# Convolution-to-recurrence seam of a hybrid encoder layer: load order, slot order and the place of three small jobs

## The edit

The reset row gets memory of its own and is loaded before the convolution. The w_in loads of GpSimd go behind halo(1). The gain and w_out loads go into the third pass of SyncE's loop. The scaling of w_out goes from GpSimd to ScalarE, three heads in its last conv slot, the fourth in front of h_slot(-7). In slots before -1, q and f come first, on TensorE, ScalarE and in GSEQ. The state outputs come one to two slots earlier. The transposes of the sample part become one step with a place for each channel, and their evictions go into slot -1.

```
@@ memory; SyncE
-        rstP = at(48128, "rstP", [128, 512], F32)
+        rstP = at(92160, "rstP", [128, 512], F32)
...
             e.dma_start(out=cbB[:], in_=cb_d.partition_broadcast(128)).then_inc(l_ch, 16)
+            e.dma_start(out=rstP[:], in_=rst64_d).then_inc(l_rst, 16)
@@ in the loop over b, under "if b == 2":
                     xg_load(0)
-            gain(NBATT, n_xattn)
-            w.wait_ge(t_x1[4], 32)
-            w.wait_ge(t_x1[3], 16)
-            for h in range(3):
-                e.dma_start(out=xr[h], in_=w_out[512 + h * 128:640 + h * 128, :]).then_inc(l_wog[h], 16)
+                    gain(NBATT, n_xattn)
+                    w.wait_ge(t_x1[4], 32)
+                    w.wait_ge(t_x1[3], 16)
+                    for h in range(3):
+                        e.dma_start(out=xr[h], in_=w_out[512 + h * 128:640 + h * 128, :]).then_inc(l_wog[h], 16)
             w.wait_ge(s_cg, 16)
             xg_load(1)
-            w.wait_ge(s_cg, 20)
-            e.dma_start(out=rstP[:], in_=rst64_d).then_inc(l_rst, 16)
@@ GpSimd
+            rstds(NBMIX, 8, 14)
+            halo(1)
             w.wait_ge(t_x1[0], 16)
             win_load(0, 0)
             win_load(1, 0)
-            rstds(NBMIX, 8, 12)
             w.wait_ge(t_x1[1], 16)
             w.wait_ge(s_xn, NBMIX + 8)
             win_load(2, 1)
             win_load(3, 1)
-            rstds(NBMIX, 12, 14)
-            halo(1)
...
-            for h in range(4):
-                w.wait_ge(l_wog[h % 3], 16 * (h // 3 + 1))
-                e.tensor_scalar(out=wout[:, 4 + h, :], in0=xr[h % 3], scalar1=gn[:, h:h + 1], scalar2=None, op0=ALU.mult).then_inc(s_wog, 1)
@@ u == -2
-                    w.wait_ge(s_yT, 20)
+                    w.wait_ge(s_yT, 17)
@@ GSEQ (the same in h_slot of TensorE and of ScalarE)
+            if u_ < -1:
+                GSEQ += [("q", u_ + 7), ("f", u_ + 7)]
             if 0 <= u_ + 3 <= 16:
                 GSEQ += [("v", u_ + 3)]
...
-            if 0 <= u_ + 7 <= 16:
+            if u_ >= -1 and u_ + 7 <= 16:
                 GSEQ += [("q", u_ + 7), ("f", u_ + 7)]
@@ TensorE
+            def y_T_sample():
+                w.wait_ge(s_yh, 20)
+                w.wait_ge(s_ymc, 16)
+                for cc in range(4):
+                    for p in range(4):
+                        mm = e.transpose(out=B7b[:, (4 * cc + p) * 16:(4 * cc + p + 1) * 16],
+                                         in_=yh[0:16, p, cc * 128:(cc + 1) * 128], identity=idb[0:16, 0:16])
+                mm.then_inc(s_yT, 1)
...
             conv_unit(3, 0)
             conv_unit(3, 1)
+            conv_out(0)
             y_T(2, 0)
             y_T(2, 1)
             h_slot(-6)
             conv_unit(3, 2)
             conv_unit(3, 3)
+            conv_out(1)
             y_T(2, 2)
             y_T(2, 3)
             h_slot(-5)
             conv_unit(4, 0)
             conv_unit(4, 1)
+            conv_out(2)
             h_slot(-4)
+            conv_unit(4, 2)
+            conv_unit(4, 3)
             y_T(3, 0)
             y_T(3, 1)
-            conv_unit(4, 2)
-            conv_unit(4, 3)
-            conv_out(0)
             h_slot(-3)
             y_T(3, 2)
             y_T(3, 3)
-            conv_out(1)
             h_slot(-2)
-            for cc in range(4):
-                y_T(4, cc)
-            conv_out(2)
+            y_T_sample()
@@ ScalarE
+            def wout_scale(h):
+                w.wait_ge(l_sm, 64)
+                w.wait_ge(t_x1[2], 16)
+                w.wait_ge(s_xn, NBMIX + 12)
+                w.wait_ge(l_wog[h % 3], 16 * (h // 3 + 1))
+                e.activation(out=wout[:, 4 + h, :], in_=xr[h % 3], func=AF.Copy, scale=gn[:, h:h + 1]).then_inc(s_wog, 1)
@@ in conv_slot(b), after ymc_out
+                    if b == 4 and cc < 3:
+                        wout_scale(cc)
@@ in h_slot, after the copy of v
+                if u == -1:
+                    for cc in range(4):
+                        ymc_out(4, cc)
...
             conv_slot(4)
+            wout_scale(3)
             h_slot(-7)
+            cvo_copy(0)
             ymc_out(2, 0)
             ymc_out(2, 1)
             h_slot(-6)
+            cvo_copy(1)
             ymc_out(2, 2)
             ymc_out(2, 3)
             h_slot(-5)
+            cvo_copy(2)
             h_slot(-4)
             ymc_out(3, 0)
             ymc_out(3, 1)
-            cvo_copy(0)
             h_slot(-3)
             ymc_out(3, 2)
             ymc_out(3, 3)
-            cvo_copy(1)
             h_slot(-2)
-            for cc in range(4):
-                ymc_out(4, cc)
-            cvo_copy(2)
```

More of the change, by code:

```diff
@@ L675, in pool @@
             ln_root(2, 128)
-            w.wait_ge(l_sm, 64)
-            for h in range(4):
-                w.wait_ge(l_wog[h % 3], 16 * (h // 3 + 1))
-                e.tensor_scalar(out=wout[:, 4 + h, :], in0=xr[h % 3], scalar1=gn[:, h:h + 1], scalar2=None, op0=ALU.mult).then_inc(s_wog, 1)
             def egl_copy(i):
@@ L914, in y_T @@
                 z = 4 * b + cc
-                rows = 128 if b < 4 else 16
                 w.wait_ge(s_yh, 4 * b + 4)
@@ L921, in y_T @@
                 for p in range(4):
-                    mm = e.transpose(out=YB(z)[:, p * 128:p * 128 + rows],
-                                     in_=yh[0:rows, p, cc * 128:(cc + 1) * 128], identity=idb[0:rows, 0:rows])
+                    mm = e.transpose(out=YB(z)[:, p * 128:p * 128 + 128],
+                                     in_=yh[:, p, cc * 128:(cc + 1) * 128], identity=idb[:])
+                mm.then_inc(s_yT, 1)
[6 more added lines that the diff above has]
+                                         in_=yh[0:16, p, cc * 128:(cc + 1) * 128], identity=idb[0:16, 0:16])
                 mm.then_inc(s_yT, 1)
@@ L1160, in h_slot @@
                 tile = 0 <= t <= 16
+                if u < -1:
+                    h_head("q", 0, i)
+                    h_head("f", 1, i)
                 if tile:
@@ L1182, in h_slot @@
                     h_state(t, 1)
-                if i <= 16:
+                if u >= -1 and i <= 16:
                     h_head("q", 0, i)
@@ L1494, in ymc_out @@
                 z = 4 * b + cc
-                w.wait_ge(s_yT, z + 1)
+                w.wait_ge(s_yT, min(z, 16) + 1)
                 w.wait_ge(l_sm, 64)
                 c0 = 512 * b
-                src = YB(z)[:, 0:512].rearrange("p (f n) -> p f n", f=4)
+                src = (YB(z)[:, 0:512] if b < 4 else B7b[:, 64 * cc:64 * cc + 64]).rearrange("p (f n) -> p f n", f=4)
                 if b < 4:
@@ L1503, in ymc_out @@
                     dst = ymc[:, cc, 2048:2112].rearrange("p (s n f) -> p f n s", s=2, f=4)
-                    src = src[:, :, 0:16].rearrange("p f (n s) -> p f n s", s=2)
+                    src = src.rearrange("p f (n s) -> p f n s", s=2)
                 e.activation(out=dst, in_=src,
                              func=AF.Silu, bias=clb[:, cc:cc + 1], scale=clg[:, cc:cc + 1]).then_inc(s_ymc, 1)
+            def wout_scale(h):
[4 more added lines that the diff above has]
+                e.activation(out=wout[:, 4 + h, :], in_=xr[h % 3], func=AF.Copy, scale=gn[:, h:h + 1]).then_inc(s_wog, 1)
             def conv_slot(b):
@@ L1540, in o_squares, with q_gate, f_log, f_exps @@
                 a.then_inc(s_osq, 1)
+            def q_gate(i7):
+                n = hn(i7)
+                qb = GBANK[GPOS[("q", i7)] % 3]
+                w.wait_ge(s_grp, made("q", i7))
+                w.wait_ge(s_qd, i7 - 1)
+                e.activation(out=qs[i7 % 2][:, 0:n], in_=qb[:, 0:n], func=AF.Silu).then_inc(s_qs, 1)
+            def f_log(i7):
+                n = hn(i7)
+                fb = GBANK[GPOS[("f", i7)] % 3]
+                w.wait_ge(s_grp, made("f", i7))
+                w.wait_ge(s_kd, i7 - 1)
+                e.activation(out=fgt[i7 % 2][:, 0:n], in_=fb[:, 0:n], func=AF.Tanh, scale=0.5).then_inc(s_tf, 1)
+                w.wait_ge(s_f, i7 + 1)
+                e.activation(out=gc[i7 % 2][:, 0:n], in_=fgt[i7 % 2][:, 0:n], func=AF.Ln).then_inc(s_lf, 1)
+            def f_exps(i6):
+                n = hn(i6)
+                w.wait_ge(s_gc, i6 + 1)
+                w.wait_ge(s_egl, i6)
+                w.wait_ge(s_qd, i6)
+                e.activation(out=eg[:, 0:n], in_=gc[i6 % 2][:, 0:n], func=AF.Exp).then_inc(s_eg, 1)
+                w.wait_ge(s_eg, i6 + 1)
+                e.activation(out=gc[i6 % 2][:, 0:n], in_=gc[i6 % 2][:, 0:n], func=AF.Exp, scale=-1.0).then_inc(s_egn, 1)
             def h_slot(u):
@@ L1545, in h_slot @@
                 a = u - 13
+                if u < -1:
+                    q_gate(i7)
+                    f_log(i7)
+                    if i6 >= 0:
+                        f_exps(i6)
                 if u >= 0:
@@ L1586, in h_slot @@
                     exps(a + 1, 1)
[L1587 to L1592, removed]
+                if u >= -1 and i7 <= 16:
+                    q_gate(i7)
                 if 0 <= t <= 15:
@@ L1595, in h_slot @@
```

(5 more changed lines are left out.)

## What the kernel has to compute

```
x += 1/2 * SwiGLU_1(RMSNorm(x))
z  = RMSNorm(x) @ W_in            # conv value, conv gate, q, f, v, g: 512 columns each
conv:  u = val * sigmoid(gate); causal depthwise conv, width 31; LayerNorm; swish     (512 ch)
hgrn:  f = lb + (1-lb) sigmoid(z_f); q = silu(z_q);  k = 1-f;  chunks of 64 frames:
       g_cum = cumsum(log f) in the chunk; q*exp(g_cum), k*exp(-g_cum)
       o_t = S_t^T q_t ; per-head RMSNorm(o, g_norm) * silu(z_g)                     (4 heads)
x += concat(conv, hgrn) @ W_out
x += MemCrossAttn(RMSNorm(x));  x += 1/2 * SwiGLU_2(RMSNorm(x));  final RMSNorm
```

## The kernel as it stood

| what | value |
|---|---|
| time, median of 3 (lowest, highest) | 1574.17 us (1571.27, 1596.57) |
| the profiled execution: its own time; span of its slowest core | 1574.87 us; 1573.3 us |
| spans of its 8 cores | 1560.2 to 1573.3 us |
| busy: TensorE, VectorE, ScalarE, GpSimd | 93%, 52%, 35%, 12% |
| TensorE busy in 590 to 610, 660 to 700, 700 to 740, 780 to 820 us | 13.57 of 20, 33.71 of 40, 28.35 of 40, 38.99 of 40 us |
| granted clock in the same four | 0.83, 0.96, 0.83, 1.00 |

### Its profile

How to read it: one execution, slowest core, us unless ns; L and a number is a source line. 1 busy time by engine, 2 the same in 40 slices (tenths; PEclk the granted TensorE clock), 3 DMA queues, 4 the chain that set the end, 5 groups by cost and what they waited for, 6 DMA issues and landing times.

```text
span 1573.3 us, 26380 instructions; the slowest of 8 cores (1560.2 to 1573.3 us)
## 1 busy us (share of the span) xinstructions
PE 1470.1 (93%) x9046; PEld 771.8 (49%) x9188; DVE 817.1 (52%) x1298; ACT 550.3 (35%) x1067; POOL 196.5 (12%) x315
## 2 busy tenths in 40 slices
PE   4999999999999988896999899998999999999996
PEld 3554554644454545662444444554554545444543
DVE  2554333344355665553677677774543434444457
ACT  3521212222112343266777674665311111111133
POOL 2411001000000021030111212113100000000012
PEclk9999999999999999998999999999999999999999
DMA  9955145683431296343232325665041200450014
GB/s 196 218 81 88 27 76 82 118 141 67 75 47 62 108 181 132 93 138 124 95 115 84 139 108 141 115 95 81 1 68 27 28 14 5 77 81 1 1 57 165
DMA packets 92113, 139.58 MB, mean 89 GB/s; under 512 B 15931, under 2 KB 65979, under 8 KB 90705
## 3 DMA queue, kind: packets, MB, share of 16 engines
q0 software_dynamic: 53488, 56.77, 25.1%
q1 hardware_dynamic: 38497, 81.12, 15.3%
HBM read 155.27 MB, written 37.15 MB: 122 GB/s over the span
## 4 chain that ended last, share of the span: by engine, by line
PE 81%; issue 4%; DVE 4%; ACT 3%; DMA 3%; SPq 2%; POOL 1%; DVEq 0%; ACTq 0%; POOLq 0%
PE ps_ta L847 9%; PE ps_tb L847 9%; PE ps_tc L864 9%; PE ps_td L864 9%; PE ps_tg L896 6%; PE ps_tf L896 6%; PE ps_te L896 6%; PE ps_tT L764 2%; PE ps_tc L1267 2%; SPq L447 1%; PE ps_ta L1047 1%; DMA sb_wu_f<-w1u 1%; PE ps_tc L1061 1%; PE ps_tb L1061 1%; PE ps_tc L1047 1%
## 5 line engine op out<-in xcount | busy, mean ns | idle before, releaser
L1426 ACT ACTIVATE sb_sg_f<-ps_ta 128x512 f32<-128x512 f32 (+2 forms) x110 | 57.4, 522 | 449.8 <-PE ps_ta L847 444.7
L1764 DVE TENSOR_TENSOR sb_hT_f<-sb_sg_f,ps_td 128x512 bf16<-128x512 f32 (+2 forms) x110 | 65.3, 594 | 235.9 <-PE ps_td L864 231.7
L1764 DVE TENSOR_TENSOR sb_hT_f<-sb_sg_f,ps_tc 128x512 bf16<-128x512 f32 (+2 forms) x110 | 65.3, 594 | 220.0 <-PE ps_tc L864 203.0
L864 PE MATMUL ps_tc<-sb_xnT_f,sb_wu_f 128*128 128x512 bf16 (+2 forms) x859 | 171.9, 342 | 1.0 <-DVE sb_hT_f L1764 0.8
L847 PE MATMUL ps_ta<-sb_xnT_f,sb_wg_f 128*128 128x512 bf16 (+2 forms) x847 | 168.9, 340 | 3.1 <-ACT sb_xnT_f L1372 1.4
L847 PE MATMUL ps_tb<-sb_xnT_f,sb_wg_f 128*128 128x512 bf16 (+2 forms) x849 | 170.3, 340 | 0.8
L864 PE MATMUL ps_td<-sb_xnT_f,sb_wu_f 128*128 128x512 bf16 (+2 forms) x849 | 170.1, 340 | 0.8
L1426 ACT ACTIVATE sb_sg_f<-ps_tb 128x512 f32<-128x512 f32 (+2 forms) x110 | 57.3, 521 | 189.8 <-PE ps_tb L847 189.6
L896 PE MATMUL ps_tg<-sb_wd_f,sb_hT_f 128*128 128x512 bf16 x460 | 120.5, 379 | 2.4 <-DVE sb_xres L1805 1.7
L896 PE MATMUL ps_te<-sb_wd_f,sb_hT_f 128*128 128x512 bf16 x459 | 120.2, 379 | 1.2 <-DVE sb_xres L1805 0.7
L896 PE MATMUL ps_tf<-sb_wd_f,sb_hT_f 128*128 128x512 bf16 x459 | 119.9, 379 | 1.4 <-DVE sb_xres L1805 0.5
(11 more groups left out here) (325 smaller groups left out, 1954.6 us busy)
## 6 DMA issues: line engine op xcount, KB each, us to landing
sb_xres<-x_in SPq DMA_DIRECT2D x16, 512.0 KB, 10.6
sb_xres<-x1d SPq DMA_DIRECT2D x16, 512.0 KB, 3.3
y_out<-sb_yb SPq DMA_DIRECT2D x16, 512.0 KB, 2.7
x2d<-sb_xres SPq DMA_DIRECT2D x14, 512.0 KB, 2.8
x1d<-sb_xres SPq DMA_DIRECT2D x3, 2048.0 KB, 7.6
sb_wd_f<-w1d POOLq DMA_DIRECT2D x5, 1024.0 KB, 19.3
sb_wd_f<-w2d POOLq DMA_DIRECT2D x5, 1024.0 KB, 8.8
sb_wg_f<-w1g POOLq DMA_DIRECT2D x4, 1024.0 KB, 16.7
```

The source lines that it names most:

```text
L864: mm = e.matmul(pu[u % 2][:, 0:n], lhsT=wus[s][:, k, fi * 128:(fi + 1) * 128], rhs=xnT[b][:, k, :], start=(k == 0), stop=(k == KC - 1))
L1426: e.activation(out=sg[u % 2][:, 0:n], in_=pg[u % 2][:, 0:n], func=AF.Silu).then_inc(s_sg, 1)
L1764: e.tensor_tensor(out=hT[i % 2][:, fi, 0:n], in0=sg[u % 2][:, 0:n], in1=pu[u % 2][:, 0:n], op=ALU.mult).then_inc(s_h, 1)
```

## Expected

The prediction took TensorE (93% busy) to bound the kernel. Its terms, -7 us for the w_in loads, +6 for the fourth scaling and -7 for slot order and transposes, summed to -8 us: 1566 us, range 1553 to 1580.

## Measured

Slower: a run takes 1.2% more time than it did.

| | before | after |
|---|---|---|
| executions, median (lowest to highest) | 6: 1573.47 us (1571.27 to 1596.57) | 6: 1593.55 us (1588.73 to 1751.52) |
| ratio after to before, 95% interval | | 1.0115 [1.0099, 1.0132] |
| profiled execution: its time; span of its slowest core | 1574.87 us; 1573.3 us | 1588.9 us; 1587.4 us |
| spans of its 8 cores | 1560.2 to 1573.3 us | 1551.1 to 1587.4 us |

The account below looks back on a forecast made before the run.

Parts of the forecast that it names:

- The change acts only on the stretch between the convolution and the steady recurrence: Whole kernel: only some 570 to 740 us are affected, where TensorE waits for transfers and for ScalarE.
- The w_in loads behind the halo copy: Start of the conv units: TensorE's 6.4 us idle for ubuf and its slow first matmuls go, gaining 6 to 8 us.
- The reset row's wait of 7.4 us: First scan, in the second place: the scan loses its 7.4 us wait for rstP.
- The fourth scaling of w_out on ScalarE: Ahead of the first recurrence slot: its row lands near 682, head 0's gate starts near 683, costing about 6 us.
- The slot order and the sample transposes: Recurrence slots: waits of 6.45 us for evictions and 2.42 us behind vtm go; 6 to 8 us back, ScalarE's chain remains.
- Sum: Whole kernel: -7 + 6 - 7 = -8 us, giving 1566 us; nothing follows that could give it back.
- Strongest way to the other side: Second slot: held ScalarE holds VectorE's conv evictions, TensorE stops 8 us or more, restarts at low clock, loads collide: 1584 us.

## Afterwards

### Why the prediction was right in the seam and wrong in the time

The prediction was 1566 us, from 1553 to 1580; the measured time was 1593.55 us, ratio 1.0115 [1.0099, 1.0132]. The main cause of that outcome is no part of the seam, the stretch that the change acts on. In the profiled execution two neighbouring cores ran the first feed-forward stage, from about 55 to 215 us, at a granted clock of 0.81, while the other six had 1.00. They reached the convolution at 578 us and the others at 550 to 556 us, 22 to 28 us earlier, and the kernel's time is that of its slowest core. From the convolution to the end the two slow cores took no longer than the rest (1009.3 and 1005.5 us, the others 1000.7 to 1009.2), and all eight together took 6.7 us less than in the kernel before (1006.3 against 1013.0 us, means). All six executions of the first measurement had at least one pair of cores at a low clock; in the same executions the cores without it took 1561.1 us. Measured again, in 11 executions (the second measurement), the unaltered changed kernel took 1568.95 us, ratio 0.9959 [0.9942, 0.9976], and the nine executions without the low clock took 1564.6 to 1572.3 us.

That the changed kernel does not have to run at the low clock is shown, and so is that other kernels have it too. The kernel before had it in 11 of 37 executions, the changed kernel in 2 of its 11 in the second measurement, the loads of w_in alone in 5 of 14, the reset row alone in 2 of 10, the changed kernel with the loads put back in none of 10, with the fourth scaling later in 1 of 4. That the change has no part in how often, or how, the clock falls is not shown. Why the first six of the changed kernel all had it stays open. Four of them had the light form, one pair or two and 1588.7 to 1595.6 us. On the chip of the part-by-part experiments that form came in 2 of 19 executions of the kernel before, in 1 of 4 with the loads alone and in none of 24 with the other three edits; on the chip of the second measurement it came in none of 39, of any kernel. Which chip the first measurement ran on is not known, so a trait of that chip cannot be told from chance. Only the profiled execution shows where in the kernel the clock fell.

The Trainium skill bears on this: "TensorE: Matmul & The Clock Gate", Part 1 (The HAM clock gate), describes a peak-current limiter that takes a die to 13/16 of the clock (81.2%) once three of its cores run dense matmuls. The size agrees with the 0.81 here. Its extent and its regularity do not: two cores of the die had 0.81 and the other two 1.00 under the same load, and 65 of the 92 executions listed core by core, with four dense cores on each die, had no core below 0.98 on average. The measurement decides: here it is an event of some executions, on a pair or on a die.

Step by step:

- "The change acts only on the stretch between the convolution and the steady recurrence" held for the instructions: the first edited one, the load of the reset row, was issued at 583.0 us in the slowest core, 368 us after its low clock had ended. The step that failed is what was built on it, that the rest of each core's span stays as in the profile of before, and so that the sum of the seam gives the time. In its place the runs showed a first stage that, without any edit to it, took 22 to 28 us longer on two cores. The range of 13 to 14 us to either side had no room for that.
- The w_in loads behind the halo copy, forecast to gain 6 to 8 us: 5.5 and 4.9 us in two measurements of this part alone, about 3.9 us when taken out of the changed kernel. The wait of 5.9 us (median of the cores; 6.4 in the slowest) ahead of the first conv unit went, but in some cores stops of up to 3.6 us that nothing in the profile ends appeared in the conv units behind the later loads; what they are stays open. The forecast was somewhat too large. It also said that these loads are needed 60 us after their issue at 578.6 us; the first matmul on them ran at 659.3 us, 80 us later, which leaves the argument as it is.
- The reset row's wait of 7.4 us had no term of its own in the sum. With that row alone moved, cores without the low clock gained 0.4 us, which is within the error. Right.
- The fourth scaling of w_out on ScalarE, forecast to cost 6 us, since ScalarE would stand until about 683 us: it stood 19.3 us in the core shown, and the scaling ran at 667 to 675 us in the six cores at full clock, since the row landed earlier than estimated. TensorE waited 7.9 to 10.6 us behind it in these cores. Putting the scaling behind the first slot and two evictions gave about 5.0 us. The mechanism was right. That 6 and 5 lie so close is in part luck: by that move the first scan came 10 to 13 us earlier, and only some 5 us of it reached the end.
- The slot order and the sample transposes, forecast at 6 to 8 us: what is left of the whole is -6.3 us (mean span of the cores without the low clock, 1561.4 against 1567.7) + 4.9 (loads) - 5.0 (scaling) + 0.4 (reset row) = -6.0 us, or -7.0 with 3.9 for the loads. It is a remainder over two chips and was not run alone. The traces agree with it: the wait of 6.45 us for the evictions is gone and the one of 2.42 us behind the copy of v (vtm) is down to 0.6 to 0.8, while a new wait of 2.6 us for ScalarE's chain (kdT) came up, as the forecast had said that this chain would hold back a part.
- Sum: -8 us forecast. Cores without the low clock gained 6.3 us on average, and the slowest core, where no clock was low, 6.7 us (1574.05 to 1567.39). The forecast 1566 us lies inside the nine executions without the low clock, not inside the time on record.
- "Strongest way to the other side", 1584 us by a held ScalarE, a stop of TensorE that ends at the low clock, and a collision of loads: the stop of 8 us or more in the second slot did come (9.0 us in the core shown), and the eight matmuls behind it took 3.23 us instead of 1.89, at a granted clock of 0.53. The other two parts did not: TensorE's waits for VectorE's conv output were 1.4 to 1.9 us where they had been 1.5 to 3.6, and the later ubuf copies cost it at most 1.7 us in any core. The shorter slots paid for the stop. The slowness on record came another way.

### What to carry to other kernels

With a metric that takes the slowest of eight cores, look at the spans and the granted clock of every core before explaining a difference, and compare the cores with full clock. When a profile puts the loss in a stage that the diff does not touch, measure the same kernel again, beside the kernel before, before undoing any part of it. A job taken off an idle engine still costs where it stands: in front of a chain it holds the chain for as long as its data travels (19 us here). Behind the first slot and two evictions it waited 2.1 us, and about 5 us of the kernel's time came back.

### What the hardware showed that was not expected

- A granted clock of 0.81 can hold two neighbouring cores of a die for some 160 us while the die's other two stay at 1.00 under the same work.
- Such executions come in very different sizes for one and the same program: the kernel before took 1595.0 us with cores 2 and 3 hit, and 1828.9 us with cores 4 to 7 at a mean clock of 0.81 to 0.82.
- Busy time does not show it: in 60 to 100 us of one execution of the changed kernel TensorE was 39.65 us busy at 0.81 and 39.51 us at 1.00, with 182 against 234 matmuls.
